# Layer 0's last three output chunks, second norm and first three MLP products, computed by halves of the tokens

**Profile.** The page is one execution under the profiler, slowest core; times in us unless marked ns, Lnnn a source line. Parts: engine busy times, 40 slices in busy tenths (PEclk is TensorE's granted clock), DMA queues, the critical chain, the costliest instruction groups (busy, mean ns, idle before and its releaser), DMA issues.

```text
span 1696.2 us, 27976 instructions
## 1 busy us (share of the span) xinstructions
PE 1636.1 (96%) x10354; PEld 1404.8 (83%) x10354; DVE 1148.8 (68%) x2026; ACT 905.3 (53%) x1971; POOL 485.9 (29%) x936
## 2 busy tenths in 40 slices
PE   6998998999999999898999999999999999999998
PEld 4874586888888878577999887899899878999998
DVE  5568838877877347866555678785555787775555
ACT  4456725435352535656555666674544665764543
POOL 2442013000000021502000134187752161586720
PEclk9999999999999999999999999999999999999999
DMA  9524224555455322114545445433255445333451
GB/s 362 182 92 157 100 99 154 198 199 190 168 185 175 118 87 100 50 51 151 187 165 196 152 160 199 143 136 121 101 199 175 174 144 176 142 122 129 149 181 44
DMA packets 106681, 254.95 MB, mean 150 GB/s; under 512 B 2790, under 2 KB 9588, under 8 KB 103476
## 3 DMA queue, kind: packets, MB, share of 16 engines
q1 hardware_dynamic: 105178, 250.57, 41.6%
q0 software_dynamic: 1088, 2.56, 0.7%
q10 hardware_dynamic: 282, 0.04, 0.0%
HBM read 252.11 MB, written 1.05 MB: 149 GB/s over the span
## 4 chain that ended last, share of the span: by engine, by line
PE 51%; DVE 7%; ACT 3%; issue 1%; POOL 1%; ACTq 0%; POOLq 0%; DVEq 0%
PE ps L1373 12%; PE ps L1375 11%; PE ps L1374 11%; PE ps L1686 2%; PE ps L1688 2%; PE ps L1687 2%; DVE big_r L2537 2%; PE ps L1805 1%; PE ps L1808 1%; PE ps L1800 1%; ACT big_r L1913 1%; PE ps L1590 1%; DVE cst_r L2537 1%; DVE hT_r L2537 1%; PE ps L1622 1%
## 5 line engine op out<-in xcount | busy, mean ns | idle before, releaser
L1913 ACT ACTIVATE big_r<-ring 128x1024 fp32r<-128x1024 f32 (+2 forms) x224 | 234.9, 1049 | 374.3 <-PE ps L1375 353.3
L2537 DVE TENSOR_TENSOR big_r<-ring,big_r 128x1024 fp32r<-128x1024 f32 (+2 forms) x224 | 275.3, 1229 | 227.4 <-ACT big_r L1913 226.9
L1374 PE MATMUL ps<-big_r 128*128 128x256 f32 (+1 forms) x1064 | 352.9, 332 | 0.0
L1373 PE MATMUL ps<-hT_r,big_r 128*128 128x256 f32 (+1 forms) x768 | 245.7, 320 | 0.4 <-DVE big_r L2537 0.4
L1373 PE MATMUL ps<-big_r 128*128 128x256 f32 (+1 forms) x720 | 240.4, 334 | 3.6 <-DVE big_r L2537 1.7
L1375 PE MATMUL ps<-hT_r,big_r 128*128 128x256 f32 (+1 forms) x768 | 242.1, 315 | 0.0
L1375 PE MATMUL ps<-big_r 128*128 128x256 f32 (+1 forms) x720 | 237.9, 330 | 0.0
L1036 POOL TENSOR_TENSOR sq<-sq 128x256 f32<-128x256 f32 (+1 forms) x30 | 35.5, 1183 | 698.4 <-ACT sq L1870 696.9
L1374 PEld LDWEIGHTS ps<-big_r 128*128 128x128 f32 x1064 | 202.3, 190 | 18.4
L1373 PEld LDWEIGHTS ps<-hT_r,big_r 128*128 128x128 f32 x768 | 146.3, 191 | 9.6 <-issue 1.0
L1375 PEld LDWEIGHTS ps<-hT_r,big_r 128*128 128x128 f32 x768 | 146.2, 190 | 9.3
(11 more groups left out here) (433 smaller groups left out, 4263.9 us busy)
## 6 DMA issues: line engine op xcount, KB each, us to landing
ring<-in_w_in SPq DMA_DIRECT2D x42, 2048.0 KB, 7.8
ring<-in_w_mlp SPq DMA_DIRECT2D x32, 2048.0 KB, 8.7
ring<-in_w_mod SPq DMA_DIRECT2D x24, 2048.0 KB, 8.0
ring<-in_w_out SPq DMA_DIRECT2D x4, 2048.0 KB, 7.9
ring<-in_w_out_a SPq DMA_DIRECT2D x4, 2048.0 KB, 8.1
ring<-in_w_out_b SPq DMA_DIRECT2D x4, 2048.0 KB, 8.1
ring<-in_w_o SPq DMA_DIRECT2D x4, 2048.0 KB, 8.1
ring<-in_w_in SPq DMA_DIRECT2D x2, 1536.0 KB, 14.3
```

Source lines behind the costliest of these rows:

```text
L1373: mm(b[:, 0:T], w_hi[:, k, :], hi(k), start=(j == 0), stop=False)
L1374: mm(b[:, 0:T], w_hi[:, k, :], lo(k), start=False, stop=False)
L1913: act_fn(hi, raw, ACT.Copy).then_inc(hi_ready, 1)
L2537: V.tensor_tensor(lo, raw, hi.bitcast(F32), ALU.subtract).then_inc(lo_ready, 1)
```

**Old kernel.**

| what | us |
|---|---|
| median of 3 runs (lowest to highest) | 1698.12 (1696.68 to 1700.93) |
| the profiled execution, its own time | 1698.03 |
| its span in the profile | 1696.2 |
| TensorE busy | 1636.1 (96%) |
| VectorE busy | 1148.8 (68%) |
| ScalarE busy | 905.3 (53%) |
| GpSimd busy | 485.9 (29%) |
| from the residual of one output chunk of layer 0 to the next, 24 matmuls of 512 columns | 249.76 to 255.20 |
| mean of one `lo` subtraction, 128x1024 | 1.229 |
| issue of the first MLP weight slot, and ScalarE's first operation on it | 246.72, 255.41 |

**Task.**

```python
def first_block(...):                       # per layer i, for latents and context tokens
    ...
    x = x + gate1 * (mix @ w_out[i])        # output product, D = 1024 in and out
    h = modulate(rms_norm(x, g_norm2[i]), shift2, scale2)
    x = x + gate2 * mlp(h, w_mlp1[i], w_mlp2[i])
    ...

def rms_norm(x, g):
    xf = x.astype(jnp.float32)
    y = xf * lax.rsqrt(jnp.mean(xf * xf, axis=-1, keepdims=True) + NORM_EPS)
    return (y * g.astype(jnp.float32)).astype(x.dtype)

def modulate(h, shift, scale):
    return h * (1.0 + scale) + shift
```

**Modification.** In layer 0 alone, output chunks 5, 6 and 7 are made in two halves of 256 tokens each, context first, in banks of their own for the context half: TensorE makes 5, 6, 7 of the context, then 5 of the latents, the context's column sum, then 6 and 7 of the latents, a modulation product, the latents' column sum and the other modulation product. The three chunks' weights have to be there at once, so they go to buffers that are free at that time, and the split of the last granule comes one chunk earlier. GpSimd adds the squares of chunks 5 and 6 by halves. ScalarE and VectorE make the norm, its root and the eight chunks of `h_hi` and `h_lo` first for the context, then for the latents, with the residuals of the latents' chunks and the splits of the MLP's granules set between them. The first three MLP products run over the eight chunks for the context and then for the latents, into the two halves of the same three banks. In layer 0 ScalarE no longer splits the remaining output granules ahead of the first squares. Semaphores are added for the halves (their declarations are left out here).

```diff
@@ -239,6 +239,9 @@
         for m in range(KC):
+            if i == 0 and m == HALVED[0]:
+                for c in HALVED:
+                    take((tag, "first", c), c % 4)
@@ -247,6 +250,8 @@
         take((tag, "n2"), 4)
+        if i == 0:
+            take((tag, "n2first"), 7)
@@ -324,7 +329,9 @@
 OUT_BUFS = (0, 1, 2, 0, 1, 2, 1, 2)
-OUT_SPLIT = (4, 5, 6, 6, 7, 8, 8, 8)
+OUT_SPLIT = ((4, 5, 6, 6, 8, 8, 8, 8), (4, 5, 6, 6, 7, 8, 8, 8))
+HALVED = (5, 6, 7)
+HALVED_BUFS = {5: ("mlp", "third"), 6: ("mlp", 1), 7: ("win", "pT")}
...
@@ -805,7 +818,8 @@
             phase(("win", i), granules_in(i), lambda j: IN_BUFS[j])
-            phase(("wout", i), granules_out(i), lambda j: ("out", OUT_BUFS[j]))
+            phase(("wout", i), granules_out(i),
+                  lambda j: HALVED_BUFS[j] if i == 0 and j in HALVED else ("out", OUT_BUFS[j]))
@@ -851,7 +865,7 @@
             if key[1] == "wout":
-                return first_gran["wout", key[0][1]] + OUT_SPLIT[key[2]]
+                return first_gran["wout", key[0][1]] + OUT_SPLIT[key[0][1]][key[2]]
@@ -1034,6 +1048,28 @@
                     nc.gpsimd.tensor_tensor(sum_slot(0, T), sum_slot(0, T), sum_slot(k, T), ALU.add).then_inc(sq_summed, 1)
+            def halves_summed(key):
+                made, done = summed_at[key]
+                for k in range(1, HALVED[0]):
+                    pool.wait_ge(sq_ready, made + k + 1)
+                    if k >= 2:
+                        pool.wait_ge(sq_summed, done + k - 1)
+                    nc.gpsimd.tensor_tensor(sum_slot(0, TOK), sum_slot(0, TOK), sum_slot(k, TOK), ALU.add)\
+                      .then_inc(sq_summed, 1)
+                pool.wait_ge(sq_summed, done + HALVED[0] - 1)
+                for j, k in enumerate(HALVED[:2]):
+                    pool.wait_ge(first_squared, j + 1)
+                    if j:
+                        pool.wait_ge(first_summed, j)
+                    x, y = (sum_slot(a, TOK)[:, 0:SEQ] for a in (0, k))
+                    nc.gpsimd.tensor_tensor(x, x, y, ALU.add).then_inc(first_summed, 1)
+                for k in HALVED[:2]:
+                    pool.wait_ge(sq_ready, made + k + 1)
+                    pool.wait_ge(sq_summed, done + k - 1)
+                    x, y = (sum_slot(a, TOK)[:, SEQ:TOK] for a in (0, k))
+                    nc.gpsimd.tensor_tensor(x, x, y, ALU.add).then_inc(sq_summed, 1)
@@ -1167,7 +1203,10 @@
                           .then_inc(pooled, 1)
-                squares_summed((tag, "n2"), TOK - t0_of(i))
+                if i == 0:
+                    halves_summed((tag, "n2"))
+                else:
+                    squares_summed((tag, "n2"), TOK - t0_of(i))
@@ -1304,6 +1343,22 @@
                 fill(mm(b[:, 0:T], cc("ones"), sum_slot(KC - 1, T), start=False, stop=True), key)
+            def half_summed(key, half):
+                b = start_bank(key)
+                cols = slice(half * SEQ, (half + 1) * SEQ)
+                made, done = summed_at[("a", 0), "n2"]
+                if half == 0:
+                    pe.wait_ge(first_summed, 2)
+                    mm(b[:, 0:SEQ], cc("ones"), sum_slot(0, TOK)[:, cols], start=True, stop=False)
+                    pe.wait_ge(first_squared, 3)
+                else:
+                    n_made[0] += KC
+                    pe.wait_ge(sq_summed, done + KC - 2)
+                    mm(b[:, 0:SEQ], cc("ones"), sum_slot(0, TOK)[:, cols], start=True, stop=False)
+                    pe.wait_ge(sq_ready, made + KC)
+                fill(mm(b[:, 0:SEQ], cc("ones"), sum_slot(KC - 1, TOK)[:, cols], start=False, stop=True), key)
@@ -1361,9 +1416,9 @@
                         source[0] = None
-            def split_product(n, hi, lo, T, order=tuple(range(KC))):
-
-                key = granules[n][2]
+            def split_product(n, hi, lo, T, order=tuple(range(KC)), key=None):
+                key = key or granules[n][2]
@@ -1375,18 +1430,18 @@
                 fill(last, key)
-            def split_products_in_step(n0, hi, lo, T, third=False):
+            def split_products_in_step(n0, hi, lo, T, third=False, at=0, parts=1):
                 keys = [granules[n0 + g][2] for g in range(2 + third)]
-                banks = [start_bank(key) for key in keys]
+                banks = [bank(key) if at else start_bank(key) for key in keys]
...
                     w_hi, w_lo = gran_bufs[n0 + g]
-                    b = banks[g][:, 0:T]
+                    b = banks[g][:, at * T:(at + 1) * T]
...
                     last = mm(b, w_lo[:, k, :], hi(k), start=False, stop=(k == KC - 1))
-                    if k == KC - 1:
+                    if k == KC - 1 and at == parts - 1:
@@ -1634,21 +1689,36 @@
                 source[0] = (mix_ready, KC * i, 1)
-                for m in range(KC):
+                for m in range(HALVED[0] if i == 0 else KC):
...
                         params_transposed(m)
-                summed_squares((tag, "n2"), TOK - t0)
                 if i == 0:
-                    for n in MOD_NORM:
-                        mod_products(n, range(KC))
-                source[0] = (h_ready, h_seen[0], 1)
+                    for half, name in ((0, "first"), (1, "wout")):
+                        cols = slice(half * SEQ, (half + 1) * SEQ)
+                        for m in HALVED:
+                            split_product(first_gran["wout", i] + m, lambda k: mix_hi[k][:, cols], lambda k: hT_r[:, k, cols],
+                                          SEQ, MIX_ORDER, (tag, name, m))
+                            if (half, m) == (1, HALVED[0]):
+                                half_summed((tag, "n2first"), 0)
+                    mod_products(MOD_NORM[0], range(KC))
+                    half_summed((tag, "n2"), 1)
+                    mod_products(MOD_NORM[1], range(KC))
+                else:
+                    summed_squares((tag, "n2"), TOK - t0)
+                    source[0] = (h_ready, h_seen[0], 1)
...
                         n = first_gran["mlp", i] + 4 * j + m
-                        if (j, m) == (0, 0):
+                        if (j, m) == (0, 0) and i == 0:
+                            for half, ready, before in ((0, first_ready, 0), (1, h_ready, h_seen[0] - KC)):
+                                cols = slice(half * SEQ, (half + 1) * SEQ)
+                                source[0] = (ready, before, 1)
+                                split_products_in_step(n, lambda k: h_hi[:, k, cols], lambda k: h_lo[:, k, cols], SEQ, True,
+                                                       half, 2)
+                        elif (j, m) == (0, 0):
@@ -1869,6 +1939,33 @@
                 act_fn(sum_slot(k, T), xT[:, k, t0:TOK], ACT.Square).then_inc(sq_ready, 1)
+            def half_squared(k, half, last, made):
+                cols = slice(half * SEQ, (half + 1) * SEQ)
+                done = summed_at[("a", 0), "n2"][1]
+                await_drained(act, last)
+                if k == KC - 1:
+                    if half == 0:
+                        act.wait_ge(first_summed, 1)
+                    else:
+                        act.wait_ge(sq_summed, done + KC - 3)
+                else:
+                    act.wait_ge(sq_summed, done + k - 2)
+                act_fn(sum_slot(k, TOK)[:, cols], xT[:, k, cols], ACT.Square).then_inc(made, 1)
+            def half_root(key, half, made):
+                n = n_r[0]
+                cols = slice(half * SEQ, (half + 1) * SEQ)
+                await_bank(act, key)
+                if half == 0 and n >= 2:
+                    act.wait_ge(*rstd_release[n - 2])
+                r = rstd[:, n % 2, cols]
+                link(act_fn(r, bank(key)[:, 0:SEQ], ACT.Ln, bias=epsc[:, 0:1], scale=1.0 / D))
+                link(act_fn(r, r, ACT.Exp, scale=-0.5))
+                act_fn(nt[:, n % 2, cols], r, ACT.Square).then_inc(made, 1)
+                n_r[0] += half
@@ -1935,6 +2032,13 @@
                     last.then_inc(h_hi_ready, 1)
+            def half_shifted(k, half, normed, seen, made):
+                cols = slice(half * SEQ, (half + 1) * SEQ)
+                act.wait_ge(normed, seen + k + 1)
+                act_fn(h_hi[:, k, cols], nt[:, k % 2, cols], ACT.Identity, bias=mod[:, 0, 24 + k, half:half + 1])\
+                    .then_inc(made, 1)
@@ -2139,21 +2243,43 @@
                 hi_to(o0 + 3)
-                for k in range(KC):
+                g0 = first_gran["mlp", i]
+                for k in range(HALVED[0] if i == 0 else KC):
...
                     square_summed((tag, "n2"), k, key, t0)
-
-                    hi_to(first_gran["mlp", i] + max(0, AHEAD_MLP[i] + k - KC))
-                g0 = first_gran["mlp", i]
-                hi_to(g0 + 3)
-                reciprocal_root((tag, "n2"), P, TOK - t0, D)
+                    if i:
+                        hi_to(g0 + max(0, AHEAD_MLP[i] + k - KC))
+                if i == 0:
+                    for k in HALVED:
+                        half_squared(k, 0, (tag, "first", k), first_squared)
```

(94 more changed lines are left out.)

**Outcome.** About level: a run takes 0.14% more time than it did.

The changed kernel took 1700.74 us (median of 20 runs, 1698.79 to 1704.75) against 1699.14 us for the kernel before (20 runs, 1696.68 to 1701.06). The ratio is 1.0014, with a 95% interval of 1.0008 to 1.0020: slower by 1.4 to 3.4 us.

What follows compares the result with a forecast made beforehand. TensorE was held bound by the norm before the first MLP product, and inside it by VectorE. Earlier start, later waits, half width and clock summed to -2.5 to +2.5 us, most likely -1: 1697.1 us, range 1693.5 to 1701.0.

Steps and rivals of the forecast that it cites:

- the sum: Over the norm and first MLP products of layer 0: terms add to between -2.5 and +2.5 us, most likely -1.
- the small gain expected: Whole kernel: most likely -1 us, forecast as no measurable change; 0.13 for faster by over 0.3%, 0.80 for within 0.3%.
- the fourth weight's split: Behind the first three MLP products: the shorter tail uncovers about 0.5 us of this split.
- start 0.5 to 2 us earlier: First MLP product behind the norm: VectorE's chain allows it at 263 to 265, against 265.28 before, saving 0.5 to 2 us.
- The mechanism: Before the first MLP product: VectorE's residuals, root steps, eight half-width pairs and second subtraction set its start, 263 to 265.
- head start: TensorE ahead of the first MLP product: six half chunks, both column sums and the modulation end near 262.
- wait about 1.2 us more: Third MLP product: waits for a subtraction that stands behind the second root, about 1.2 us more.
- half width to cost 1 us: Halved MLP products: 256-wide ones follow by 0.12 us, against half of 0.227 for 512-wide, giving back 1 us.
- the shorter tail 0.5 us: End of the first three MLP products: the shorter tail uncovers about 0.5 us of the fourth weight's split.
- The clock was to decide: TensorE behind the norm: a wait of 2 to 3 us instead of 3.55 may keep full speed, saving near 3 us.
- With the clock down: TensorE behind the norm: if the clock falls all the same, the change ends about 2 us slower.

**Why the prediction was wrong: the sum ended one stage too early.**

The main cause of the slowdown is that VectorE paces the MLP products behind the changed stage, and the change brings TensorE into waiting for it. VectorE starts its queue there when MLP product 0 ends, and works almost without a pause from 281.8 to 303.8 us, more than half of it a modulation partial that the MLP doesn't need. In halves, product 0 releases its buffer later, 42.87 us behind the last operation that both kernels have in common (VectorE's residual of output chunk 4) against 41.84, and TensorE then waited 1.92 us for the sixth product's weight, where the kernel before had under 0.2 us. With 5.4 us of that partial moved into VectorE's idle time ahead of the queue, the wait vanished, and the stretch from the last common operation to a DMA issue behind the MLP's first products went from 91.13 us to 88.31, where the kernel before has 88.47. The same move in the kernel before gave 0.34 us.

The changed stage is not free either, and the clock hides it. In the kernel before 6.1 us of the first MLP products ran at the lower clock (0.427 us from one 512-wide matmul to the next, against 0.227), which by an estimate from these figures cost 2.9 us. Nine matmuls lie from one of these rows of the kernel before to the other:

```profile
266.70 0.63 PE L1386 MATMUL ps<-hT_r,big_r 128*128 128x512 f32 x1
...
270.54 0.63 PE L1386 MATMUL ps<-hT_r,big_r 128*128 128x512 f32 x1
```

In the changed kernel's profiled execution the clock stayed up there, and yet the fourth product came only 0.9 us sooner. So at equal clock the stage got 2.0 us longer. The whole sum, from the last common operation to the DMA issue, is then 2.0 us for the stage, less 2.9 us of clock, plus 1.92 us of waiting for VectorE, plus 1.6 us for the 3.4 us at the lower clock behind that wait: 2.6 us, with 2.66 measured.

All runs together say the same. A run's span times its mean granted clock estimates what it would take at full clock. The estimate counts the lower clock as a loss also where TensorE waits anyway. The means:

| kernel | runs | mean granted clock | at full clock, us (standard error) |
|---|---|---|---|
| before | 33 | 0.9917 | 1683.1 (0.2) |
| before, with the partial moved | 11 | 0.9923 | 1683.1 (0.6) |
| changed (not taken together with the others) | 20 | 0.9937 | 1688.3 (0.3) |
| changed, with dummy matmuls in place of the wait | 11 | 0.9929 | 1687.1 (0.6) |
| changed, with the partial moved | 11 | 0.9926 | 1684.7 (0.4) |
| changed, with product 0 ended early | 11 | 0.9927 | 1685.2 (0.4) |

At equal clock the change costs 4 to 5 us. With the partial moved, 1.6 us of that are left, which is near the 2.0 us of the stage; the rest is VectorE's queue. The higher mean clock gives back 3.4 us of it in the changed kernel's runs, and 2.0 us in those with the dummy matmuls.

Point by point:

- **No measurable change was forecast, most likely 1 us faster.** The time came out slower by 1.4 to 3.4 us, 0.08 to 0.20%. It is within 0.3% and within the range given, but clear of the noise, and on the side opposite to the small gain expected. That it stayed within the range is in part luck: the terms left out, 1.92 us of waiting and 1.6 us of clock behind it, happened to be about as large as the clock gained. The step that failed is that the sum stopped at the fourth weight's split, as if what TensorE had gained there would last. VectorE's load behind it was never looked at. A window of the kernel before, 292 to 300 us, would have shown it: VectorE busy 7.78 of 8 us, TensorE 7.99, and the sixth product begins 0.15 us behind the end of the subtraction it needs. So any lead of TensorE, and any delay of VectorE's queue, becomes a wait there.
- **The first MLP product was to start 0.5 to 2 us earlier.** It didn't. It began 26.33 us behind the last common operation before the change and 26.56 us behind it after. The mechanism was right, VectorE ended the wait (3.12 us, on the second weight's subtraction, where it had been 3.55), but its chain of residuals, root, eight pairs and subtraction ended 0.7 us later than even the smaller gain of 0.5 us allows. TensorE was ready 3.12 us before it could start, so its own head start was worth nothing.
- **The third product was to wait about 1.2 us more, half width to cost 1 us, the shorter tail 0.5 us.** The wait was 0.59 us. The half-width price held: 0.12 us from one matmul to the next at full clock, 0.9 us more for the 144. The shorter tail (behind products 0 and 1 there are 15 half-width matmuls of product 2, in place of 15 of full width) is the sign of what mattered: product 0 ends nearer to the end of the three. It was priced only for the fourth weight, where no wait was left to see (VectorE's subtraction ended at 283.04 and the product began at 283.38), and not for the queue that starts there.
- **The clock was to decide: if it stays up, near 3 us are saved.** Half right. In the profiled execution it did stay at its upper level through the MLP's first products (1.00 in 268 to 272 us, 0.57 before), the fourth product came 0.9 us sooner behind the last common operation (45.53 against 46.44 us), and the time was lost all the same: a wait of 1.92 us and then 3.4 us at the lower level from 296.9 on. In an execution of the changed kernel with dummy matmuls only further on, the clock fell within the MLP stage (0.60 in 268 to 272 us), the fourth product came 0.1 us later than before, and the clock stayed up later on. By the DMA issue behind the stretch they lost 2.66 and 2.04 us. With the clock down the forecast had the change about 2 us slower, and that execution was 2.04 us slower. The match is luck: it lost them to the wait for VectorE, which the forecast didn't have.
- **The Trainium skill, TensorE: Matmul & The Clock Gate, What's actually happening**, says that the number of matmuls at the lower clock varies from run to run of one kernel. The traces agree: with the same instructions up to there the time at the lower level behind the norm was none in one execution and 3.4 us in another.
- **Filling the wait doesn't help.** With eight dummy matmuls in its place the clock stayed at 1.00 from 292 to 304 us and the time was still 1.0015 (1.0006 to 1.0023) of the kernel before. What is lost is by VectorE's lateness, not by TensorE's idleness. In that execution the clock had fallen earlier, within the stage, so it doesn't show what a fall behind the wait costs by itself.
- **What stays open.** The ratios of the single experiments are wide against 2 us and overlap: 1.0002 (0.9993 to 1.0011) with the partial moved, 1.0006 (0.9997 to 1.0016) with product 0 ended early by another order of the same matmuls, 1.0014 (1.0008 to 1.0020) for the change. The attribution rests on the stretches in the traces, one execution each (88.31 and 88.94 us without the wait, 91.13 and 90.51 with it, 88.47 before), and on the estimate at equal clock. Of the 2.0 us that the stage got longer, 0.2 us of later start, 0.6 us of wait and 0.9 us of half width are seen; the rest is not traced. And about 0.3 us of the slowdown lies outside the profiled span: the time of an execution exceeds its span by 2.12 us (median) in the changed kernel and by 1.80 us in the kernel before. It shows in every variant: 2.12 to 2.18 us in the three with the change, 1.82 in the kernel before with the partial moved. What that is was not tried; the six more semaphores and the longer programs are candidates only.

The half that worked shows in the kernel before, too: its norm costs TensorE 3.55 us of waiting and about 3 us of clock. The halves take back some of the clock (none at the lower level there in one execution of the changed kernel, 3.4 us in two with a further edit, 6.8 us in a third), but not the wait: VectorE has the same 16 pairs of operations to do in both, and the first eight of them stand in front of the second weight's subtraction.

**What to carry to other kernels.**

A gain at one wait lasts only if the engine that ends the next wait has slack: before forecasting, read the busy share of every engine in the 20 us behind the change, and what event starts its queue. When a product is split by its free axis and kept in step with others, its end moves towards the end of the group; if that end frees a buffer, everything behind it moves too. When the clock differs between two executions, compare them at equal clock too: here it covered 2 us by which the changed stage had grown. Compare two traces from the last operation that they share, since absolute times can differ by more (here 1.1 us) than the effect.

**What was not expected of the hardware.**

A wait of 1.92 us was followed, 0.5 us after its end, by a fall of TensorE's clock to its lower level for 3.4 us, while a wait of 3.12 us in the same execution, 32 us earlier, was not; in three executions of the changed kernel with one edit more, the clock was at the lower level for 3.4, 3.4 and 6.8 us around the same 3.12 us wait or behind it. The length of a wait alone doesn't tell whether the clock falls.

VectorE ran its whole backlog in the order of its program, with TensorE waiting for one subtraction that stood behind 2.86 us of work that nobody needed yet. The Trainium skill says so as a rule in the page TensorE: Matmul & The Clock Gate, in the section Architectural detail: the array is 16× 32×32, not 1× 128×128: the queues of ScalarE and VectorE are strictly first in, first out. The rows at 292.32 and 295.09 us agree with it.
